# The first units of a second attention: one drain ahead of exponentials, sums and roots later

**Profiler page.** The page is one execution under the profiler, slowest core; times in us unless marked ns, Lnnn a source line. Parts: engine busy times, 40 slices in busy tenths (PEclk is TensorE's granted clock), DMA queues, the critical chain, the costliest instruction groups (busy, mean ns, idle before and its releaser), DMA issues.

```text
span 1110.8 us, 15900 instructions
## 1 busy us (share of the span) xinstructions
PE 1075.1 (97%) x6171; PEld 894.1 (80%) x6171; DVE 821.0 (74%) x1281; ACT 567.0 (51%) x874; POOL 122.7 (11%) x111
## 2 busy tenths in 40 slices
PE   3999999999999999999999999999999999999998
PEld 1785786888888888988888898877777788888887
DVE  1678789899999888988664777688664867676743
ACT  1475456564544434455444564767565445545532
POOL 0000000000000025000000002236554000000000
PEclk9998999999999999999999999999999999999999
DMA  9988972867989784867855466534333455656552
GB/s 325 353 287 176 350 275 75 307 197 276 341 278 334 274 288 154 313 225 252 269 189 189 127 210 192 169 112 136 114 115 114 152 157 163 187 188 188 185 197 102
DMA packets 145712, 237.00 MB, mean 213 GB/s; under 512 B 5449, under 2 KB 87014, under 8 KB 145382
## 3 DMA queue, kind: packets, MB, share of 16 engines
q1 hardware_dynamic: 137984, 220.59, 59.0%
q10 hardware_dynamic: 6374, 12.75, 4.1%
q0 software_dynamic: 1280, 2.64, 0.7%
HBM read 229.39 MB, written 6.57 MB: 212 GB/s over the span
## 4 chain that ended last, share of the span: by engine, by line
PE 71%; DVE 13%; DMA 6%; ACT 4%; issue 3%; POOL 2%; ACTq 1%; SPq 1%; DVEq 0%; POOLq 0%
PE bank L709 68%; DMA ring<-in_ffn_w_in 4%; DVE ring_lo L1976 4%; PE bank L851 3%; DVE modacc L2105 1%; DMA ring<-in_ffn_w_out 1%; ACT w_hi L1536 1%; DVE small L2208 1%; ACT aux L1636 1%; DVE y_tok L2325 1%; DVE small L2327 1%; ACTq L1567 1%; POOL ring_lo L2957 1%; DMA big<-in_ln_b 1%; DVE y_tok L2427 1%
## 5 line engine op out<-in xcount | busy, mean ns | idle before, releaser
L1536 ACT ACTIVATE w_hi<-ring 128x1024 fp32r<-128x1024 f32 (+3 forms) x312 | 314.1, 1039 | 240.1 <-PE bank L709 200.8
L1976 DVE TENSOR_TENSOR ring_lo<-ring,w_hi 128x1024 fp32r<-128x1024 f32 (+4 forms) x290 | 337.7, 1199 | 133.8 <-ACT w_hi L1536 133.6
L709 PE MATMUL bank<-h,w_hi 128*128 128x512 f32 (+1 forms) x1152 | 276.5, 376 | 1.0 <-ACT tmp L1764 0.5
L709 PEld LDWEIGHTS bank<-h,w_hi 128*128 128x128 f32 x1152 | 191.6, 189 | 30.9 <-issue 4.0
L709 PE MATMUL bank<-w_hi,h 128*128 128x512 f32 (+4 forms) x640 | 190.6, 383 | 2.9 <-ACT big L1831 2.2
L709 PEld LDWEIGHTS bank<-h,ring_lo 128*128 128x128 f32 x1056 | 151.0, 190 | 14.9
L709 PE MATMUL bank<-h,ring_lo 128*128 128x256 f32 x1056 | 155.7, 282 | 0.0
L709 PEld LDWEIGHTS bank<-w_hi,h 128*128 128x128 f32 x640 | 118.5, 188 | 27.0 <-issue 5.0
L709 PE MATMUL bank<-ring_lo,h 128*128 128x512 f32 (+4 forms) x320 | 114.3, 379 | 0.0
L709 PE MATMUL bank<-w_hi,ff_hi 128*128 128x512 f32 x264 | 102.9, 390 | 0.0
L709 PE MATMUL bank<-ring_lo,ff_hi 128*128 128x512 f32 x264 | 102.7, 389 | 0.0
(11 more groups left out here) (282 smaller groups left out, 1343.1 us busy)
## 6 DMA issues: line engine op xcount, KB each, us to landing
aux<-in_w_mod SPq DMA_DIRECT2D x24, 2048.0 KB, 10.2
ring<-in_ffn_w_in SPq DMA_DIRECT2D x88, 512.0 KB, 5.4
ring<-in_w_in SPq DMA_DIRECT2D x24, 1024.0 KB, 5.0
ring<-in_ffn_w_out SPq DMA_DIRECT2D x22, 1024.0 KB, 5.6
ring<-in_w_ffn_in SPq DMA_DIRECT2D x44, 512.0 KB, 4.5
ring<-in_attn_w_qkv SPq DMA_DIRECT2D x12, 1024.0 KB, 14.8
ring<-in_w_ffn_out SPq DMA_DIRECT2D x11, 1024.0 KB, 5.0
bias_rows<-srow ACTq DMA_DIRECT2D x1, 5376.0 KB
```

The lines of the kernel that those rows point to most:

```text
L709: return nc.tensor.matmul(o, l, r, start=start, stop=stop, **kw)
L1536: nc.scalar.activation(half_of(i, 0, half), raw_half(i, half), ACT.Copy).then_inc(w_hi, 1)
L1976: V.tensor_tensor(half_of(i, 1, half), raw_half(i, half), half_of(i, 0, half).bitcast(F32), ALU.subtract).then_inc(w_lo, 1)
```

**Old kernel.**

| what | value |
|---|---|
| median of 3 runs | 1110.83 us (1110.23 to 1112.25) |
| the profiled execution, by the clock of the runs | 1112.73 us |
| its span in the trace | 1110.8 us |
| TensorE, VectorE, ScalarE, GpSimd busy | 1075.1, 821.0, 567.0, 122.7 us |
| TensorE busy from 740 to 745 us | 3.21 of 5.00 us |
| TensorE busy from 745 to 755 us | 10.00 of 10.00 us |
| TensorE busy from 755 to 760 us | 4.59 of 5.00 us |
| TensorE busy from 760 to 830 us | 70.00 of 70.00 us |
| TensorE's granted clock from 690 to 840 us | 1.00 of full speed |

**Reference program.**

```python
z = _rms(x, norm1_g) @ w_in                  # queries, keys, values, gates of A, B, C
a_q = _rms(a_q.reshape(bsz, seq, A_HEADS, HEAD_DIM), qk[0])
c_k = _rms(c_k, qk[5])                       # the same for the other queries and keys
_, idx = lax.top_k(score, topk)              # A: the best keys
logits = einsum("bqhd,bqkd->bhqk", q, k) * scale + bias
p = softmax(logits); o = einsum("bhqk,bqkd->bqhd", p, v)
x = x + (g[0]*(o_a @ w_a) + g[1]*(o_b @ w_b) + g[2]*(o_c @ w_c)) @ w_out
```

**Patch.** In unit 0, ScalarE reads the two token tiles of z8 out of their banks before the exponentials of unit 2 and not after them. VectorE sums block 7's squares in unit 1 and not ahead of unit 0, scales C's keys in unit 1 and not in unit 0, scales A's roots in unit 8 and not in unit 1, and runs every pair of key-choice rounds one unit later. GpSimd takes the last roots (A's queries) one token tile at a time, after the first and after the second `mix` panel.

```diff
 # ScalarE
                 if u == 0:
                     empties(nc.scalar.activation(pcT, v3(result(act, "cmpT")[:, 0:TT * P], TT), ACT.Copy), "cmpT")
+                if u == 0:
+                    for piece in DENSE_AT[0]:
+                        dense_out(piece)
                 if u + AHEAD < len(UNITS2):
                     exps2(u + AHEAD)
                 if u in LATE_FEATURES:
                     features(LATE_FEATURES[u])
-                for piece in DENSE_AT[u]:
+                for piece in DENSE_AT[u] if u else ():
                     dense_out(piece)
 # VectorE
             compressed_probs()
-            wait_emptied(dve, ("z", 7, 0))
-            wait_emptied(dve, ("z", 7, 1))
-            head_sums(7)
-            mean_squares(7, 2)
             for piece in DENSE_FIRST:
                 next_low(piece)
             for u in range(len(UNITS2)):
                 ...
-                if u == 0:
+                if u == 1:
+                    wait_emptied(dve, ("z", 7, 0))
+                    wait_emptied(dve, ("z", 7, 1))
+                    head_sums(7)
+                    mean_squares(7, 2)
                     dilated_normed()
-                if u == 1:
+                if u == 8:
                     inverse_root()
                     scaled_roots(SS_AQ, SS_AK)
                 if u == 8:
                     mask_bias(0)
                 if u == 11:
                     mask_bias(1)
-                for i in (2 * u - 2, 2 * u - 1):
+                for i in (2 * u - 4, 2 * u - 3):
                     if 0 <= i < TT * TOPK // 8:
                         top_keys(i)
 # GpSimd
-            def head_roots(part):
+            def head_roots(part, tiles=range(TT)):
                 ...
             head_roots(1)
-            head_roots(2)
+            mix0 = panel_at[("mix", (0, 1), 0)]
+            for tt in range(TT):
+                split_to(mix0 + tt)
+                head_roots(2, (tt,))
             split_to(len(panels) - 1)
```

More of the change, by code:

```diff
@@ L2967, in inverse_root @@
                 nc.gpsimd.tensor_tensor(dst, src, exponent, ALU.pow).then_inc(rstd_done, 1)
-            def head_roots(part):
-                roots[0] += 1
-                pool.wait_ge(var_done, roots[0])
+            def head_roots(part, tiles=range(TT)):
+                if tiles[0] == 0:
+                    roots[0] += 1
+                    pool.wait_ge(var_done, roots[0])
                 lo, hi = SS_PARTS[part]
-                for tt in range(TT):
+                for tt in tiles:
                     for at in range(lo, hi, 7):
@@ L2978, in head_roots @@
                                                       ALU.pow)
-                ins.then_inc(rstd_done, 1)
+                if tiles[-1] == TT - 1:
+                    ins.then_inc(rstd_done, 1)
             def token_root(tt):
```

**Forecast.** TensorE was taken to bound the stage, with at most 2.2 us to win; the gain at z8 is given back at z9, so 1110.8 + 0.2 gives about 1111.0 us; predicted 1110.9 us, range 1109.0 to 1112.4.

**After the run.** The edit hardly moved the run time (+0.33%).

The changed kernel takes 1114.71 us (median of 11 runs, 1112.45 to 1116.45) against 1111.29 us for the kernel before (11 runs, 1108.24 to 1112.48). The ratio is 1.0033, with a 95% interval of 1.0025 to 1.0041: slower by about a third of a per cent, some 3.4 us. The forecast was 1110.9 us, within 1109.0 to 1112.4.

What follows compares the result with a forecast made beforehand.

Steps and rivals of the forecast that it cites:

- the wait at z8 goes: TensorE's 1.79 us wait: ScalarE, reading z8 first, frees its banks by about 740 us, before TensorE asks at about 742.
- the gain is given back at z9: TensorE, 1.8 us ahead, waits at z9 about 2.4 us in place of 0.41 and resumes near 756.5.
- unit 4's minimum comes only some 0.2 us later: VectorE's minimum, for which unit 4's exponentials wait, comes some 0.2 us later than 753.08.
- The sum of moved work: VectorE up to unit 4's minimum: 1.7 - 1.35 - 0.2 (idle, less key rounds and root scaling), some 0.2 us later.
- about 2.4 were forecast: TensorE's wait at z9, behind unit 4's exponentials, was to be about 2.4 us in place of 0.41.
- whether GpSimd's roots fit between its panels: GpSimd's moved roots were claimed to fit its gaps; no time was added for them.
- unit 2's minimum come about 1.4 us earlier: VectorE drops the 1.21 us sum and 0.2 us of scaling, so unit 2's minimum comes about 1.4 us earlier.
- The rival named for slower: Unit 9, VectorE 84% busy: key rounds cost TensorE 1.5 us, late roots 0.8, giving 1113.3; slower had chance 0.09.

**Why the prediction was wrong.**

TensorE waited twice before the change, 1.79 us until ScalarE had read z8 out of its bank and 0.41 us for z9. The change removed the wait at z8, and it was paid again at z9. The main cause of the loss is that two short VectorE instructions, which now fell into the time of GpSimd's subtractions, stood blocked for 2.05 us. So the wait at z9 became 3.40 us, with a new one of 1.18 us shortly before it, and after them TensorE's clock was at half. Taking the blocking away (GpSimd's subtractions started 2.1 us later, counted from the same event) brought the ratio from 1.0033 to 1.0015; keeping TensorE at work in the wait as well brought it to 0.9998 (0.9989 to 1.0007). So of the loss about 2 us (0.18%) are the blocking and about 2 (0.17%) the clock; within the uncertainty of the ratios that is the measured loss of some 3.4 us.

- **That the wait at z8 goes: right.** TensorE's 1.79 us of idle time ahead of the first z9 piece went to 0.
- **That the gain is given back at z9: right, and shown alone.** With only ScalarE's early read of z8 the wait at z9 grew from 0.41 to 2.47 us and TensorE restarted 20.06 us into the stage, before 20.03. With ten small extra products of TensorE in that wait, which held the clock up, it took 1110.84 us against 1110.63 (ratio 1.0002, 0.9993 to 1.0011). The early read is worth nothing by itself, since z9 is read behind unit 4's exponentials, which hang on VectorE and began 16.90 us into the stage, before 16.87.
- **That unit 4's minimum comes only some 0.2 us later: the failed step.** It came 2.28 us later. The sum of moved work was sound: with the blocking removed the restart was 0.25 us late, and the wait at z9 was 2.70 us where about 2.4 were forecast. What the sum left out is that the same instructions cost more in their new place. The scaling of 24 roots took 1.27 us and not 0.17, and unit 3's product of 4 columns 1.11 us and not 0.16; each ended when one of GpSimd's subtractions ended (749.13 and 750.36 against about 749.1 and 750.33 us). Unit 4's exponentials then began 2.28 us late and TensorE restarted 2.27 us late. The forecast asked whether GpSimd's roots fit between its panels, which they did, and did not ask what VectorE would meet there. The change itself brought the two together. The forecast had unit 2's minimum come about 1.4 us earlier, and it came 1.34 us earlier; by as much GpSimd's first subtraction came earlier too (12.43 against 13.77 us into the stage), while VectorE's two instructions came later. The early read by itself does not do that: with it alone the subtraction began at 13.80 us. The trace of the kernel before could have warned: there unit 5's product of 4 columns took 0.71 us beside such a subtraction.
- **The clock had no term at all.** All waits were summed as if the work after them ran at one speed. After 1.18 and 3.40 us of idle time within 7 us, TensorE's granted clock was 0.50 from 757.38 to 763.06 us, and the work that had taken 15.86 us took 18.51, which is 2.65 us in the profiled execution. When 20 small extra products filled the wait, the clock stayed at 1.00 and the same work took 15.87 us. In other executions the clock seems to fall less or not at all: with the early read alone, the four executions with a mean clock of 0.997 or more took 1108.18 to 1110.89 us, the eight at 0.995 or less 1112.02 to 1114.42. That mean covers the whole kernel, and one execution of each kernel has a trace, so where the clock fell in the others is not shown; the kernel before had 0.995 in 8 of 31 executions too. In the profiled executions one wait of 2.47 us cost more than two of 1.79 and 0.41, after which the clock stayed at 1.00: the stage took 37.54 against 35.89 us.
- **The rival named for slower (later key rounds and roots in unit 9, 1113.3 us) was not what happened.** TensorE was busy 59.45 of the 60 us between 800 and 860 us both before and after, and the changed kernel with the blocking and the clock taken out is no slower than the kernel before.

The Trainium skill's page "SBUF — State Buffer", section "Who interferes with whom", describes the blocking: a VectorE `tensor_scalar` in certain modes, or an instruction with two SBUF inputs against a GpSimd instruction that reads SBUF, shares a port pair with GpSimd; whichever issues first has the pair for its whole instruction, and the other "fully blocks". Beside the subtractions the trace agrees: those two forms waited to the ends of GpSimd's subtractions, while forms that the page exempts did not grow in the same stretch (the scaling with accumulator 0.34 us, as before; the logits read from PSUM 1.40 us for two, as before). Beside GpSimd's powers it does not, and there the measurement decides: a product of two SBUF inputs, 128x4, took 0.16 us at 738.43 in the kernel before, inside a 128x7 power that ran from 737.19 to 739.04.

The Trainium skill's page "TensorE: Matmul & The Clock Gate", section "Part 1: The HAM clock gate", says that the clock's default state is throttled "and activity releases the throttle". The trace agrees in kind: the granted clock was 0.50 after the idle stretch and 1.00 again after 5.7 us of work.

**What to carry to other kernels.**

Before counting a removed wait as a gain, follow the freed engine to its next wait and ask which chain ends that one; if it is a chain that the change does not shorten, the gain is zero. When short instructions are moved, look at what the engine that may share their way to memory does at the new place, and price them by the length of that engine's instruction, not by their own; the trace of before may already hold such a pair, as it did here. Joining small waits of TensorE into one long wait can cost the clock on top, so look at the granted clock of the stretch behind it.

**What the runs showed of the hardware that was not expected.**

- A 0.16 us VectorE product of 128x4 took up to 1.11 us beside GpSimd's 128x512 subtractions. Beside one of GpSimd's roots (a 128x7 power from 737.19 to 739.04 us in the kernel before) the same form took 0.16 us at 738.43: that work of GpSimd did not block it, though it too reads and writes SBUF. Why the two differ was not tested.
- With one wait of 2.47 to 2.70 us in a kernel, the granted clock behind it fell in one trace (0.90 over the next 17.48 us, with the early read alone) and held at 1.00 in another (with GpSimd's panel later). Over the 12 executions with the early read alone, all on one chip, the mean granted clock ran from 0.993 to 1.000, so one profile is no sample of it; the clocks of all runs have to be read.
